# A MoE block's gather as one fp32 product of unnormalized rows, its first instance split between the first expert's products

## The diff under test

- The gather multiplies float32 rows of x2 with a float32 one-hot that is scaled by the token's RMS factor: 16 float32 products instead of 48 bf16 ones. The splitting into parts on ScalarE and VectorE is gone.
- The first gather is done in five parts (chunks 0, 1, 2-3, 4-5, 6-7) into four PSUM banks. Two parts stand ahead of the first expert's `up`, three between its chunks.
- The router's product has the weights stationary, four chunks side by side in the array's columns; a copy and one product with `fold` add the four parts and turn them.
- The space of the parts becomes a 23rd ring unit, unit H stays in the ring, and b2 and the last norm's factors are loaded behind expert 10's weights. Loads are in pairs of units from piece 40 on, not 48.

```diff
-RING = 22
-ONES_TO, PAIRS_TO, PLACED = 4 * UNITS, 6 * UNITS, 10
+RING = 23
+ONES_TO, PAIRS_TO, PLACED = 40, 6 * UNITS, 10
...
-        runs = [u for u in range(0, RING, count) if H not in range(u, u + count) and u + count <= RING]
+        runs = [u for u in range(0, RING, count) if u + count <= RING]
...
-        hot = sb("hot", [P, TT, SLOTS], bf16)[:, :, :]
+        hot = sb("hot", [P, TT, SLOTS])[:, :, :]
...
-                for k in range(4 * half, 4 * half + 4):
-                    last = mm(ps[:, 4 + t, 0:EXPERTS], feat_t[:, k, t * P:(t + 1) * P],
-                              router_w[:, k, :], start=(k == 0), stop=(k == KC - 1))
+                for q in range(4):
+                    rows = slice(q * EXPERTS, (q + 1) * EXPERTS)
+                    last = mm(ps[rows, 4 + t, 0:P], router_w[:, 4 * half + q, :],
+                              feat_t[:, 4 * half + q, t * P:(t + 1) * P], start=(half == 0), stop=(half == 1))
...
+            def fold_logits(t):
+
+                pe.wait_ge(logits_split, t + 1)
+                pe.wait_ge(x2_feat, 3 + t)
+                mm(ps[:, 2 + t, 0:EXPERTS], logit_parts[:, t, :], fold[:, :], start=True, stop=True).then_inc(logits_folded, 1)
...
-                    ins = v.tensor_scalar(hot[:, t, :], slot_no[:, 0, :], route[:, t:t + 1], None, ALU.is_equal)
+                    ins = v.tensor_scalar(hot[:, t, :], slot_no[:, 0, :], route[:, t:t + 1], st(S_X2 + 2 * t + 1),
+                                          ALU.is_equal, ALU.mult)
...
                 for k in range(KC):
                     for t in range(TT):
-                        for part in range(3):
-                            last = mm(gather_ps[:, k, :], h_parts[t][:, part, chunk_cols(k)], hot[:, t, :],
-                                      start=(t == 0 and part == 0), stop=(t == TT - 1 and part == 2))
+                        last = mm(gather_ps[:, k, :], x[:, t, chunk_cols(k)], hot[:, t, :], start=(t == 0), stop=(t == TT - 1))
                 last.then_inc(gather_done, 1)
...
+        FIRST = ((2, 0, 1), (3, 1, 2), (4, 2, 4), (5, 4, 6), (2, 6, KC))
...
+            def gather_first(n):
+
+                bank, lo, hi = FIRST[n]
+                if bank in [b for b, _, _ in FIRST[:n]]:
+                    pe.wait_ge(first_ready, 1)
+                for k in range(lo, hi):
+                    for t in range(TT):
+                        last = mm(by_slot(bank)[:, k, :], x[:, t, chunk_cols(k)], hot[:, t, :], start=(t == 0), stop=(t == TT - 1))
+                last.then_inc(first_gathered, 1)
+
+            GATHER_AFTER = {0: 2, 1: 3, 3: 4}
...
-            first_gather()
+            pe.wait_ge(hot_ready, 1)
+            gather_first(0)
+            gather_first(1)
             main_pass(0, first=True)
```

More of the change, by code:

```diff
@@ L77, in laid_out @@
     return {name: np.ascontiguousarray(v) for name, v in arrays.items()}
-W1_HOME, W2_HOME, SLAB, ATTN, H, SINGLE, TEMPS = 0, 8, 12, 18, 20, 21, RING
+W1_HOME, W2_HOME, SLAB, ATTN, H, SINGLE, SPARE, TEMPS = 0, 8, 12, 18, 20, 21, 22, RING
 MAIN = ((0, 4, W1_HOME), (4, 4, W1_HOME + 4), (8, 4, W2_HOME))
@@ L90, in placement @@
     after_heads = [(10, 2, ATTN), (12, 4, W2_HOME)]
-    at_end = [(16, 1, H), (17, 2, SLAB + 2), (19, 1, SLAB + 4), (20, 1, SLAB + 5), (21, 1, SLAB), (22, 1, SLAB + 1),
-              (7, 1, TEMPS)]
+    at_end = [(16, 1, H), (17, 2, SLAB + 2), (19, 1, SPARE), (20, 1, SLAB + 4), (21, 1, SLAB + 5), (22, 1, SLAB),
+              (23, 1, SLAB + 1), (7, 1, TEMPS)]
     last = {}
@@ L97, in placement @@
     in_turn = []
-    piece = 23
+    piece = 24
     while piece < PLACED * UNITS:
@@ L176, in hybrid_block_kernel @@
         extra = sb("extra", [P, 3, EXPERTS])
-        H_PARTS = 3 * D // 2
-        spare = sb("spare", [P, TT * H_PARTS])
-        h_parts = [spare[:, t * H_PARTS:(t + 1) * H_PARTS].bitcast(bf16).rearrange("p (q d) -> p q d", q=3) for t in range(TT)]
+        spare = units(SPARE)
+        SGU_AT, LAM_AT = TT * GM, TT * GM + GROUPS * P
+        logit_parts = sb("logit_parts", [P, TT, P])
+        fold = sb("fold", [P, EXPERTS])
         x = sb("x_sb", [P, TT, D])
@@ L201, in hybrid_block_kernel @@
         gate_v = h[:, 1, :].rearrange("p (t n) -> p t n", t=TT)
-        sgu_t = spare[:, TT * GM:H_PARTS].rearrange("p (g i) -> p g i", g=GROUPS)
-        rest = v_sb
+        sgu_t = spare[:, SGU_AT:LAM_AT].rearrange("p (g i) -> p g i", g=GROUPS)
         temps = feat_t[:, :, :].rearrange("p k t -> p (k t)")
         last_junk = temps[:, 0:D // 2].bitcast(bf16)
-        final_g, b2_sb = h[:, 0, :], h[0:EXPERTS, 1, :]
-        x_scaled = h[:, 1, :].rearrange("p (t n) -> p t n", t=TT)
+        late = units(H).rearrange("p (t d) -> p t d", t=TT)
+        final_g, b2_sb = late[:, 0, :], late[0:EXPERTS, 1, :]
+        x_scaled = late[:, 1, :].rearrange("p (t n) -> p t n", t=TT)
         router_w = sb("router_w", [P, KC, EXPERTS])
@@ L218, in hybrid_block_kernel @@
         gmlp_g, subln_g, sgu_b = vec_cols[:, 8:12], vec_cols[:, 12:13], vec_cols[:, 13:17]
-        lam_rows = spare[0:1, H_PARTS:H_PARTS + 4 * QK].rearrange("p (n q) -> p n q", n=4)
-        lam_work = spare[0:1, H_PARTS + 4 * QK:H_PARTS + 5 * QK + 8]
+        lam_rows = spare[0:1, LAM_AT:LAM_AT + 4 * QK].rearrange("p (n q) -> p n q", n=4)
+        lam_work = spare[0:1, LAM_AT + 4 * QK:LAM_AT + 5 * QK + 8]
         neg_lam = sb("neg_lam", [P, 1])
@@ L256, in hybrid_block_kernel, with by_slot @@
         up_ps = ps[:, 0:2, :]
-        gather_ps = ps[:, 2, :].rearrange("p (k s) -> p k s", k=KC)
+        def by_slot(bank):
+            return ps[:, bank, :].rearrange("p (k s) -> p k s", k=KC)
+        gather_ps = by_slot(2)
+        FIRST = ((2, 0, 1), (3, 1, 2), (4, 2, 4), (5, 4, 6), (2, 6, KC))
         y_ps = ps[:, 3, :]
@@ L295, in hybrid_block_kernel @@
         mix_normed, mix_turned = sem("mix_normed"), sem("mix_turned")
-        h_split, h_rest = sem("h_split"), sem("h_rest")
-        h_low, half_square, half_mean, scale_ready = sem("h_low"), sem("half_square"), sem("half_mean"), sem("scale_ready")
+        logits_split, logits_folded = sem("logits_split"), sem("logits_folded")
+        first_gathered, first_ready = sem("first_gathered"), sem("first_ready")
+        half_square, half_mean, scale_ready = sem("half_square"), sem("half_mean"), sem("scale_ready")
         mixed_done, x2_ready, heads_mixed = sem("mixed_done"), sem("x2_ready"), sem("heads_mixed")
@@ L392, in _ @@
                 load_placed(sp, *job)
-            frees = ((spatial_done, TT), (zu_done, TT), (heads_mixed, 1), (heads_mixed, 1), (mixed_done, 3), (mixed_done, 4),
+            frees = ((spatial_done, TT), (zu_done, TT), (mix_turned, 4), (heads_mixed, 1), (heads_mixed, 1), (mixed_done, 3), (mixed_done, 4),
                      (router_done, TT))
@@ L398, in _ @@
                 load_placed(sp, *job)
-            late_at = last_in[H] + 1
-            late_loaded = False
             for piece, count, unit, free_at in in_turn:
[L403 to L407, removed]
                 sp.wait_ge(units_used, free_at)
@@ L413, in _ @@
                 load(sp, PLACED, k, count, unit).then_inc(main_in[n], 16)
+            sp.wait_ge(units_used, last_in[H] + 1)
+            sp.dma_start(b2_sb, a["b_mlp2"][0]).then_inc(late_in, 16)
+            sp.dma_start(final_g, bass.AP(a["final_norm_g"].tensor, 0, [[0, P], [1, D]])).then_inc(late_in, 16)
             with sp.Fori(PLACED + 1, EXPERTS - 1 - IN_PAIRS) as e:
@@ L457, in _ @@
             step(g.memset(pick[:, :], 0.0))
+            step(g.memset(fold[:, :], 0.0))
             step(g.memset(routes[:, EXPERTS, :], 0.0))
@@ L469, in _ @@
                                      base=-part * EXPERTS, pattern=[[-1, EXPERTS]], channel_multiplier=1))
+            for part in range(4):
+                settle()
+                ins = g.affine_select(out=fold[:, :], in_=fold[:, :], compare_op=ALU.not_equal, fill=1.0,
+                                      base=-part * EXPERTS, pattern=[[-1, EXPERTS]], channel_multiplier=1)
+                if part < 3:
+                    step(ins)
+                else:
+                    ins.then_inc(consts, 1)
             pool.wait_ge(b1_in, 48)
@@ L577, in second_root, with logits_out @@
                              scale=1.0 / D).then_inc(root, 1)
[L579 to L591, removed]
+            def logits_out(t):
+                act.wait_ge(router_done, t + 1)
+                s.activation(logit_parts[:, t, :], ps[:, 4 + t, 0:P], ACT.Copy).then_inc(logits_split, 1)
             half_squares(0, 0)
@@ L595, in _ @@
             second_root(0)
-            high(0)
-            middle(0)
             half_squares(1, 0)
+            logits_out(0)
             half_squares(1, 1)
             second_root(1)
-            high(1)
-            middle(1)
+            logits_out(1)
             for t in range(TT):
@@ L817, in second_scale @@
                 v.reciprocal(r, r).then_inc(scale_ready, 1)
[L819 to L829, removed]
```

(55 more changed lines are left out.)

## The program it belongs to

```python
x = x + moe(rms_norm(x, ffn_norm_g[l]), router_w[l], router_b[l], w1, b1, w2, b2)

logits = hf @ router_w + router_b
top_v, top_e = lax.top_k(logits, TOP_K)
gate = softmax(top_v)
# for each expert e and its tokens tok, w1[e] is 1024 x 2048, w2[e] 1024 x 1024
a = hf[tok] @ w1[e] + b1[e]
a_glu, a_lin = minimum(a[:, ::2], 7.0), clip(a[:, 1::2], -7.0, 7.0)
act = a_glu * sigmoid(1.702 * a_glu) * (a_lin + 1)
y[tok] += (act @ w2[e] + b2[e]) * gate
```

## The kernel as it stood

| | |
|---|---|
| time, median of 3 (lowest to highest) | 1038.66 us (1038.38 to 1042.01) |
| the profiled execution's own time | 1039.33 us |
| its span | 1037.6 us |
| TensorE busy | 964.5 us (93%) |
| TensorE weight loads busy | 401.5 us (39%) |
| VectorE busy / ScalarE busy | 206.7 us (20%) / 155.1 us (15%) |
| moved by DMA | 423.86 MB, mean 409 GB/s |
| mean granted TensorE clock | 0.982 |
| chain that ended last | PE 57%, DMA 39% |

### One profiled run, no edit

How to read it: one execution, slowest core, us unless ns; L and a number is a source line. 1 busy time by engine, 2 the same in 40 slices (tenths; PEclk the granted TensorE clock), 3 DMA queues, 4 the chain that set the end, 5 groups by cost and what they waited for, 6 DMA issues and landing times.

```text
span 1037.6 us, 13335 instructions
## 1 busy us (share of the span) xinstructions
PE 964.5 (93%) x5672; PEld 401.5 (39%) x5672; DVE 206.7 (20%) x595; ACT 155.1 (15%) x270; POOL 24.3 (2%) x24
## 2 busy tenths in 40 slices
PE   8999999999999999889899898898989999899896
PEld 6655533333333333323333333333333333333332
DVE  2082532111111111101111111110111111111012
ACT  2051411111111111101111101011111011111113
POOL 0600000000000000000000000000000000000000
PEclk9999899999999999999999999999999999999999
DMA  9997589999999999999999999999999999999994
GB/s 342 370 425 326 203 337 402 424 427 428 428 431 431 430 431 433 428 435 432 431 432 432 431 431 433 431 432 432 431 433 430 424 433 428 427 429 428 426 424 179
DMA packets 26096, 423.86 MB, mean 409 GB/s; under 512 B 3153, under 2 KB 4050, under 8 KB 6002
## 3 DMA queue, kind: packets, MB, share of 16 engines
q1 hardware_dynamic: 24962, 422.08, 96.2%
q10 hardware_dynamic: 1104, 1.32, 0.4%
HBM read 422.34 MB, written 1.05 MB: 408 GB/s over the span
## 4 chain that ended last, share of the span: by engine, by line
PE 57%; DMA 39%; DVE 1%; ACT 1%; issue 1%; SPq 0%; DVEq 0%; ACTq 0%
DMA ring<-in_w_mlp 38%; PE ps L1281 31%; PE ps L1300 10%; PE ps L1068 3%; PE ps L1144 3%; PE ps L1328 2%; PE ps L1231 2%; PE ps L1024 1%; PE ps L1058 1%; PE ps L1128 1%; DMA ring<-in_w_in 1%; ACT v_sb L614 1%; PE ps L1049 1%; PE ps L1167 1%; PE ps L1222 0%
## 5 line engine op out<-in xcount | busy, mean ns | idle before, releaser
L1281 PE MATMUL ps<-ring,v_sb 128*64 128x512 f32 x2040 | 460.8, 607 | 35.8 <-DMA ring<-in_w_mlp 35.2
L1281 PEld LDWEIGHTS ps<-ring,v_sb 128*64 128x64 f32 x2040 | 152.7, 140 | 327.0 <-issue 310.3
L1300 PE MATMUL ps<-ring,v_sb 128*64 128x512 f32 x1024 | 226.8, 595 | 21.3 <-ACT v_sb L614 21.3
L962 DVE COPY pick_now<-pick 96x64 bf16 (+1 forms) x31 | 5.9, 191 | 683.9 <-PE ps L1281 683.9
L1300 PEld LDWEIGHTS ps<-ring,v_sb 128*64 128x64 f32 x1024 | 70.6, 137 | 156.9 <-issue 128.0
L610 ACT ACTIVATE feat_t<-feat_t 128x512 f32<-128x512 f32 x32 | 20.2, 630 | 474.9 <-DVE feat_t L908 474.9
L1328 PE MATMUL ps<-y_sb,scatter 64*128 64x512 f32 x256 | 63.6, 615 | 0.3 <-issue 0.3
L1231 PEld LDWEIGHTS ps<-hot,spare 128*128 128x128 bf16 x1488 | 52.0, 118 | 23.6 <-issue 23.6
L1231 PE MATMUL ps<-hot,spare 128*128 128x64 bf16 x1488 | 55.3, 198 | 0.0
L616 ACT ACTIVATE y_sb<-ps 128x512 f32<-128x512 f32 x32 | 19.1, 597 | 230.0 <-PE ps L1300 230.0
L610 ACT ACT_TABLE_LOAD x32 | 41.1, 1283 | 8.1 <-DVE n_extra L950 7.5
(11 more groups left out here) (192 smaller groups left out, 417.1 us busy)
## 6 DMA issues: line engine op xcount, KB each, us to landing
ring<-in_w_mlp SPq DMA_DIRECT2D x67, 4096.0 KB, 20.4
ring<-in_w_mlp SPq DMA_DIRECT2D x35, 2048.0 KB, 19.8
ring<-in_w_mlp SPq DMA_DIRECT2D x45, 1024.0 KB, 13.2
ring<-in_w_in SPq DMA_DIRECT2D x4, 2048.0 KB, 17.0
ring<-in_w_out_heads SPq DMA_DIRECT2D x1, 2048.0 KB, 23.5
ring<-in_w_out_gate SPq DMA_DIRECT2D x2, 1024.0 KB, 9.1
ring<-in_w_in SPq DMA_DIRECT2D x1, 1024.0 KB, 10.4
x_sb<-in_x SPq DMA_DIRECT2D x2, 512.0 KB, 10.8
```

The costliest lines, as they stand in the source:

```text
L1281: last = mm(up_ps[64 * j:64 * j + 64, i, :], gathered_t[:, k, :], up_cols(weights, i, j), start=False, stop=(k == U1 - 1))
L1300: last = mm(y_ps[64 * j:64 * j + 64, :], act_t[:, 2 * i + b, 64 * j2:64 * j2 + 64], units(unit)[:, at + 512 * j:at + 512 * j + 512], start ...
```

## Timing with the edit

| | before | after |
|---|---|---|
| time, median (lowest to highest) | 1039.95 us (1038.38 to 1042.01) | 1247.9 us (1247.18 to 1249.37) |
| span of the profiled execution | 1037.6 us | 1246.5 us |
| TensorE busy | 964.5 us | 1211.7 us |
| weight loads busy | 401.5 us | 605.3 us |
| mean granted clock | 0.982 | 0.89 |

The account below looks back on a forecast made before the run. TensorE was taken to bind up to expert 10, then alternating with loads on a full DMA queue; the later handover adds 9 us: 1038.7 + 9 = 1048 us, range 1037 to 1055.

Parts of the forecast that it names:

- the handover: At expert 10, from TensorE to loads: expert 11's B lands at 437.4 instead of 428.6, 9 us carried to the end.
- the price of a record: In the gather: 32 records at about 108 ns each make 3.5 us; each pass grows by about 1.75 us.
- The clock: TensorE's clock in the gather and `down`: the prediction named no change and gave it no term in the sum.
- The start: Before the first `up`: shorter router, dropped splits and split gather start it some 3 us earlier; about 1 us remains.
- The way to the other side: Gather's weight load hides, gather near 1.7 us, loads bind throughout, 5 us back: 1033 us; faster by over 0.5%: 0.15.

## Looking back

### Why the prediction was wrong

**The main cause.** The change made the gather a float32 product whose stationary tile (the operand that is loaded into the array first) takes every fourth float32 column of x2, 16 bytes apart. With it each of the 32 records (matmul instructions; a float32 product has two) takes 235 ns, at either clock, so a gather takes 7.5 us instead of 1.7. In the slow gather the granted clock falls from 1.00 to 0.50, and the turns (transposes) and the `down` products behind it run partly at 1.2 GHz. A pass grows from 26.3 to about 34.6 us, past the 29.1 us that its loads need. With the 128 columns side by side and nothing else changed, the kernel took 1059.2 us, not 1247.9; with every second column it took 1062.2 us. With 48 bf16 products again and the rest of the change kept it took 1037.2 us, where the kernel before, run beside it, took 1039.3 us.

**What bounds the kernel.** The prediction had TensorE alone set the pace up to expert 10 and the weight loads from there, with the handover between them deciding. That read the kernel before rightly, and it is why a gather that costs more is paid at once.

**The step that failed: the price of a record.** The prediction took 108 ns for a record of the gather from the router's records, since they "have the same stationary tile", and made 3.5 us for a gather. The tile had the same shape and type but not the same step: the router read neighbouring columns. The right price was 235 ns, and the gather 7.5 us. The kernel before had a weak sign of it. Its turns of x2 have x2 as the stationary tile with that step too, those of the activations read neighbouring columns. The views of the two tiles (load time in ns, least/median/most):

```profile
L1024 PEld LDWEIGHTS ps<-ident,x_sb x16: 195/209/259, 113.0 to 119.4; 128*128 128x128 f32 x16
...
L1024 PEld LDWEIGHTS ps<-ident,feat_t x8: 139/141/143, 146.4 to 173.4; 128*128 128x128 f32 x8
```

A load of 209 ns where the other takes 141 was a reason to doubt the router's price. It didn't give the right one: eight of these turns took 1.11 us in all, where eight records of the changed kernel's gather took 2.1 us.

```profile
113.44 1.11 PE L1024 MATMUL ps<-ident,x_sb 128*128 128x128 f32 x8
```

Why the same step on the same tile costs a turn so much less than a product of the gather, no run here shows. So the 235 ns are the price of the gather's product at this step, and not of every float32 tile read with it. The Trainium skill, "TensorE: Matmul & The Clock Gate", section LDWEIGHTS (loading the stationary operand), puts a load at columns / 1.2 ns, by which 128 columns make an estimate of 107 ns. The 113 ns between records with neighbouring columns are near it, the 235 ns with the step are not. The bf16 parts of the kernel before had the same step in columns, which is 8 bytes, and took 36 ns a record.

**The clock.** The prediction let it stay at 2.4 GHz without a word. In the changed kernel it fell from 1.00 to 0.50 in each of the 31 slow gathers, 2.7 to 6.0 us after its start, and came back 2.7 to 6.1 us into `down`. With neighbouring columns and 113 ns between records it stayed at 1.00 in the gather and the `down` looked at, and every `down` took 7.09 us. In the changed kernel the `down` products took 56.4 us more than before and the turns 20.8 us, together 77 us. So this is a second term that the sum had at nothing. The Trainium skill, same page, section What's actually happening, has the gate follow how busy the array was. The rows here can't confirm that: the busy column reads 1.00 where the clock fell and where it stayed.

**The handover.** The sum made the loads bind again behind expert 10, with a shift of 9 us. In the changed kernel they never bind: at 34.6 us a pass TensorE is the limit to the end. With neighbouring columns, that is with nearly the record price that the prediction had assumed, the shift can be measured. Expert 10's `up` started at 411.95 us, not at 408.8: a pass grew by 1.97 us and not 1.75, which is 2.2 us over ten passes, and the lead of 1 us from the start was all but gone. The load chain then ran 18.2 us behind the kernel before, whose `up` of the same expert starts at 486.91 us and not at 505.10:

```profile
486.91 7.10 PE ps L1281 x32
```

So this term was half of what it measured, even for its own assumption. The prediction sent out expert 11's first four `up` chunks at 416 us and gave them and the next four 19.4 + 2 us, as if nothing stood ahead of them in the queue. In that run the load of expert 10's `down` went out at 411.5 us and landed 12.8 us later, at 424.3; expert 11's first home went out at 419.0 and landed 16.8 us later, behind it; the second went out at 425.9 and landed 19.6 us later, at 445.5, where 437.4 was forecast. Of these 8.1 us, 3.0 us come from the later issue and 5.1 us from the queue. Another 1.3 us came up to expert 13, whose load landed 30.4 us behind expert 12's and not 29.1. Ahead of that, the queue had moved 11 GB/s from 380 to 390 us, for want of a free home: a slower TensorE set when loads could go out already before expert 10. At the end the shift was 20.2 us.

**The start.** A first `up` some 3 us earlier was forecast, 3.6 us came (125.18, not 128.78 us). One pass later 1 us of the lead was to be left. With the gather put back as bf16, and all else of the change kept, 0.1 us was.

**The way to the other side.** The named rival was a weight load hidden behind the moving columns, a gather near 1.7 us, and 5 us given back: 1033 us (1038.7 - 5 is 1033.7). With the gather put back as bf16, so that it takes 1.7 us, the rest of the change gave 2 us, not 5.

### What to carry to other kernels

Before a record's price is carried from one product to another, compare the step of the stationary operand in bytes, beside shape and type: here a step of four float32 columns cost twice as much as one of one or two. Take the price from the same kind of product, too, as the turns with the same step did not pay it. A change of type changes the step in bytes without a line of the indexing being touched. And even with neighbouring columns the float32 gather was a loss: 3.7 us instead of 1.7, and 20 us in all. Where an engine has only 10% of a pass to spare (26.3 against 29.1 us), count what the change puts on it 31 times before what it saves once.

### What the runs showed of the hardware

- Pace of the gather's float32 records, with a stationary tile of 128 x 128 and 64 moving columns, by the step of the stationary columns: 4 bytes 113 ns, 8 bytes 119 ns, 16 bytes 235 ns. With bf16 and 8 bytes: 36 ns.
- Float32 turns of the same x2 with a step of 16 bytes took 1.11 us for eight records, with loads of 209 ns where neighbouring columns had 141 ns; the gather's eight records took 2.1 us.
- With the step of 16 bytes the pace was the same at a granted clock of 0.50 and 1.00 (8 records in 2.1 us), so it doesn't follow TensorE's clock.
- The granted clock fell from 1.00 to 0.50 in a stretch that the profile shows as 100% busy with matmuls and weight loads, and cost 1.3 to 3.0 us in the `down` products behind it. At 113 and at 119 ns a record each `down` kept its 7.09 us.
- Whether bf16 tiles with a step of 16 bytes slow down in the same way wasn't tried.
